# Two written-out mixer blocks, a bias without its product, and an earlier modulation column

## Chip, core and metric

The kernel runs on one core of one Trainium2 chip. The metric is the device time of one execution in microseconds (us); lower is better. TensorE (PE) does the matrix products and transposes, VectorE (DVE) and ScalarE (ACT) move results out of the accumulation banks (PSUM) and do the elementwise work, GpSimd (POOL) and SyncE (SP) issue most transfers.

## The reference

256 tokens of width 1024, float32 throughout. A first block is run once:

```
mod = silu(c) @ ada_w + ada_b            # six vectors: sh1, sc1, g1, sh2, sc2, g2
h   = rmsnorm(x) * (1 + sc1) + sh1
qa, ka, va, qd, kd, vd = split(h @ w_in)
o_na  = attention(qa, ka, va) over a clamped 2-D neighbourhood, scores + na_rpb[dr, dc]
o_dil = attention(qd, kd, vd) over three dilated windows, scores - slope * distance
x = x + g1 * (concat(rmsnorm(o_na), rmsnorm(o_dil)) @ w_out)
h2 = rmsnorm(x) * (1 + sc2) + sh2
x = x + g2 * peer(h2)      # 8 heads x 16 experts per token: rows of two 16384 x 1024 tables
x = rmsnorm(x)
```

A second block is run twice, with its own weights each time:

```
z = rmsnorm(x) @ w_in_2                  # q, k, v, low-rank gate, output gates, latents
o_gla = chunked gated linear attention, normalized per head, * silu(g_gate)
o_mla = causal softmax attention from normalized latents, with rotary part, * silu(m_gate)
x = x + concat(o_gla, o_mla) @ w_out_2
```

## The kernel before

Tokens lie in two tiles of 128 rows (`xrow`, `hrow`). PE needs the transposed copy `hT` (8 pieces of 128 features by 256 tokens): PE transposes a tile into two banks, ACT copies them into `hT`. A product of one tile with a 1024 x 512 weight chunk is 8 steps, seen in the trace as 16 matmul instructions. Each engine runs its own written-out instruction order; semaphores join them. The eight banks of PSUM are given out by `plan_banks()`, a fixed list in the order in which jobs come on PE; `claim` waits until the bank's former user has been copied out, `drained` waits for one named copy.

**Front.** SP streams 2 MB weight chunks through a ring of four places (`wring`), in the order of the list `W1`, each as soon as the place's former chunk was used. The first four chunks (`ADA[0..3]`) give the columns of the first two modulation vectors: DVE sums a chunk over its 8 k-steps into `first_sums` (`ada_summed` counts finished chunks), PE multiplies the sums with a column of ones, 16 instructions a chunk (L1211). Behind the second chunk DVE writes the normalized rows (`unit_rows`), which PE transposes ("xT"). Once both column groups ("adac" 0 and 1) are out, DVE scales and shifts `hT` in place (L1656), and PE starts the q and k products of the neighbourhood heads (L1183). The later modulation chunks 4 to 11 are summed by DVE at places set in `front_schedule()` ("sum ada") and turned into rows by one product each ("ada", L1196).

**Neighbourhood bias.** Sixteen small transfers on POOL's queue fetch, for each query row, a window of the table `na_rpb` in reverse query order within each 64 queries (`na_raw`). PE multiplies with a permutation `flip` to turn the order round ("nab", 8 products), DVE subtracts the result from `na_window` (L1690). POOL then loads the dilated heads' bias (2 MB) and the gain tables.

**Heads.** `front_schedule()` interleaves 16 heads: scores "S", softmax, transposed probabilities "PT", product with v "PV", and between them the blocks of the dilated heads' projections. Then the output product, the router, and the experts: 512 gathers of 128 table rows each, issued by POOL (L730), DVE dot products against the u rows (L1882), PE accumulating the v rows (L1388, `peer_group`).

**Second block.** On PE it is a loop over two layers (L1415). In order: transposes of tile 0 ("zT"), q and k of the linear attention for it ("gqk", L1164), "c" (latents); the same for tile 1; "gv" 0; transposes of the normalized latents ("cT", L1429); gate logits "gl"; "uq" and "ukv" (L1446, L1450); "gv" 1; "keT"; "A"; state updates "U" (L1482); gate products "gg" 0, 1 and "mg" 0; "go" (L1499, L1504), which waits for the states from DVE (L2075); "mg" 1; transposes "qnT", "knT", "qrT", "krT"; four softmax heads in the order of `mla_schedule()` ("ms" scores, "mPT" transposes, "mPV" product); transposes "cT2" of the linear half inside it and of the softmax half behind it; at last the four output products "y2" (tile 0, both column halves, then tile 1), each 16 instructions. DVE adds them to `xrow`. SP reloads the ring with eight chunks a layer. One transfer writes the result.

Of the kernel before, what the change touches and what calls it, by code (L numbers as in the profile page):

```python
# [26 lines left out]
P = 128  # L27
S = 256
# [36 lines left out]
for _name, _w in (("ident", 128), ("flip", 128), ("na_window", 512), ("segment", 256), ("same_chunk", 128),  # L65
                  ("causal", 384), ("inv_freq", 32), ("iota", 16)):
    CONST[_name] = (_at, _at + _w)
    _at += _w
# [3 lines left out]
def shape_constants():  # L72
# [10 lines left out]
    put("flip", (p[:, None] // 64 == p[None, :] // 64) & (p[:, None] % 64 == 63 - p[None, :] % 64))  # L83
# [4 lines left out]
    put("na_window", np.where(inside, 0.0, NEG).reshape(P, -1))  # L88
# [49 lines left out]
def front_schedule():  # L138
# [58 lines left out]
def mla_schedule():  # L197

    out = []
    for h in range(MH + 2):  # L200
        if h < MH:
            out.append(("ms", h))
        if 1 <= h <= MH:
            out.append(("mPT", h - 1))
        if h >= 2:
            out.append(("mPV", h - 2))
        if h == MH:
            out.append(("cT2", 0))
    return out


def plan_banks():
    b = Banks()
    b.plan(("cols",))
    for t in range(NT):
        for g in range(2):
            b.plan(("xT", t, g))
    for i in range(2):
        b.plan(("adac", i))
    for job in front_schedule():  # L220
# [18 lines left out]
        elif kind in ("nab", "ada", "S", "PT"):  # L239
            b.plan(job)  # L240
# [27 lines left out]
    for t in range(NT):  # L268
        for g in range(2):
            b.plan(("zT", t, g))  # L270
        if t == 0:
            for j in range(2):
                b.plan(("gqk", j))
        b.plan(("c", t))
# [10 lines left out]
    for odd in range(2):  # L285
        b.plan(("A", odd), 6 + odd)
    for i in range(3):
        b.plan(("U", i))
    for t in range(NT):
        b.plan(("gg", t))  # L290
    for t in range(NT):
        b.plan(("mg", t))
    for odd in range(2):
        b.plan(("go", odd), 6 + odd)
    for t in range(NT):
        b.plan(("qnT", t))
        b.plan(("knT", t))
    b.plan(("qrT",))
    b.plan(("krT",))
    for kind, i in mla_schedule():  # L300
        if kind == "mPV":
            if i == 0:
                for qt in range(NT):
                    b.plan(("mo", qt), 6 + qt)
        elif kind == "cT2":
            for t in range(NT):
                b.plan(("cT2", t, 0))
        else:
            b.plan((kind, i))
    for t in range(NT):  # L310
        b.plan(("cT2", t, 1))
    for t in range(NT):
        for ch in range(2):
            b.plan(("y2", ch, t))
# [1865 lines left out]
```

## Time and profile before

| | |
|---|---|
| median of 3 runs | 1290.45 us (1287.18 to 1293.89) |
| the profiled execution | 1287.6 us, span 1285.7 us |
| PE busy | 1054.8 us (82% of the span), 3339 matmuls |
| DVE busy | 635.1 us (49%) |
| ACT busy | 271.8 us (21%) |
| POOL busy | 535.4 us (42%) |
| moved by DMA | 361.74 MB, of these 276.39 MB by the gathers |

A stretch in which PE is busy all the time is set by PE's list of products. A stretch in which the DMA share is close to 1 may be set by arrivals. Idle time of PE is read with what ended it. A busy share says nothing by itself about what a change of one stage is worth.

### The profile page before, as it was taken

The page shows a single profiled execution, that of the slowest core. Times are in us where ns is not written, and L with a number is a line of the kernel's source. Part 1 is how long each engine was busy: PE and PEld are TensorE (multiplying, and loading weights), DVE is VectorE, ACT ScalarE, POOL GpSimd, SP SyncE. Part 2 cuts the span into 40 slices and gives each one's busy share as a digit, 9 for nine tenths or more (in the row PEclk, how much of TensorE's full clock was granted, in tenths as well). Part 3 has the DMA queues.
Part 4 walks back from the last instruction along what each step waited for, and adds up shares of the span by engine and source line. Part 5 has one row for each costly group of instructions (what it writes and reads, how often), then busy time and mean ns, then how long its engine had stood idle before and what let it go on. Part 6 is the DMA issues. An engine that isn't in the chain of part 4 may idle for free.

```text
span 1285.7 us, 11353 instructions
## 1 busy us (share of the span) xinstructions
PE 1054.8 (82%) x3339; PEld 562.4 (44%) x3339; DVE 635.1 (49%) x1472; ACT 271.8 (21%) x741; POOL 535.4 (42%) x589
## 2 busy tenths in 40 slices
PE   2999999879888677666787588677778989999988
PEld 2858665735444232222332133223234645565453
DVE  6434565866664484654665564754441143202430
ACT  3012231122121120111033020110101262215230
POOL 1400001456666676666666677666672002000000
PEclk9999999979988888989888798888999999999999
DMA  9995564889999999999999999999999533133300
GB/s 343 310 342 183 179 226 179 278 325 373 347 373 366 380 347 376 358 344 375 353 372 359 380 372 365 362 355 353 379 393 319 203 131 118 39 106 131 131 0 33
DMA packets 121596, 361.74 MB, mean 281 GB/s; under 512 B 13416, under 2 KB 16240, under 8 KB 121424
## 3 DMA queue, kind: packets, MB, share of 16 engines
q0 software_dynamic: 76000, 276.39, 57.3%
q1 hardware_dynamic: 42768, 82.97, 18.1%
q10 hardware_dynamic: 2784, 1.88, 0.5%
q8 instruction: 17, 0.28, 0.1%
q14 instruction: 27, 0.22, 0.1%
HBM read 360.15 MB, written 1.05 MB: 281 GB/s over the span
## 4 chain that ended last, share of the span: by engine, by line
PE 46%; issue 20%; POOL 12%; DMA 9%; DVE 5%; ACT 4%; another core or an unknown queue 3%; DVEq 0%; POOLq 0%; SPq 0%; ACTq 0%
PE bank L1173 14%; POOL wring L730 12%; PE bank L1388 10%; PE bank L1183 7%; DMA wring<-in_peer_u,ids 5%; DMA wring<-in_peer_v,ids 3%; PE bank L1164 2%; PE bank L1230 2%; DMA wring<-in_ada_w 1%; PE bank L1244 1%; PE bank L1338 1%; PE bank L1211 1%; PE bank L1267 1%; DVE wring L1882 1%
## 5 line engine op out<-in xcount | busy, mean ns | idle before, releaser
L1882 DVE CUSTOM_DVE_ANT_0 wring<-wring,bank 128x1024 f32<-128x1024 f32 x256 | 310.9, 1218 | 243.5 <-DMA wring<-in_peer_u,ids 206.8
L1388 PE MATMUL bank<-wring,modb 128*128 128x512 f32 x512 | 262.2, 669 | 97.8 <-issue 49.8
L730 POOL DMA_INDIRECT wring<-in_peer_v,ids x256 | 242.4, 947 | 174.4 <-issue 68.8
L1388 PE MATMUL bank<-wring,R 128*128 128x512 f32 x512 | 252.7, 643 | 73.2 <-ACT R L942 26.7
L730 POOL DMA_INDIRECT wring<-in_peer_u,ids x256 | 245.4, 959 | 89.6 <-issue 84.1
L1388 PEld LDWEIGHTS bank<-wring,modb 128*128 128x128 f32 x512 | 106.5, 214 | 253.4 <-issue 214.0
L1388 PEld LDWEIGHTS bank<-wring,R 128*128 128x128 f32 x512 | 99.6, 203 | 223.7 <-issue 188.1
L1173 PE MATMUL bank<-wring,hT 128*128 128x512 f32 (+1 forms) x448 | 194.4, 592 | 0.0
L764 POOL TENSOR_SCALAR small<-small 128x2 f32<-128x2 f32 (+3 forms) x16 | 3.1, 193 | 375.5 <-ACTq L821 217.3
L1173 PEld LDWEIGHTS bank<-wring,hT 128*128 128x128 f32 x448 | 84.8, 192 | 101.4 <-issue 101.4
L935 ACT ACTIVATE small<-small 128x8 f32<-128x8 f32 x32 | 6.7, 209 | 332.3 <-issue 215.8
L1183 PE MATMUL bank<-hT,wring 128*128 128x256 f32 x320 | 74.1, 391 | 0.9 <-DVE hT L1656 0.9
L1183 PEld LDWEIGHTS bank<-hT,wring 128*128 128x128 f32 x320 | 61.8, 196 | 12.0 <-issue 3.6
L942 ACT ACTIVATE R<-const,small 128x128 f32<-128x128 f32 x128 | 39.1, 388 | 79.7 <-DVE small L1887 31.8
L942 ACT ACTIVATE modb<-const,small 128x128 f32<-128x128 f32 x128 | 39.2, 388 | 76.5 <-issue 36.2
L1606 DVE SCALAR_TENSOR_TENSOR modb<-wring,small,modb 128x512 f32<-128x512 f32 x64 | 48.1, 752 | 14.0 <-DMA wring<-in_ada_w 10.1
L1164 PE MATMUL bank<-hT,wring 128*128 128x128 f32 x256 | 29.6, 277 | 3.3 <-ACT hT L852 3.3
L1164 PEld LDWEIGHTS bank<-hT,wring 128*128 128x128 f32 x256 | 28.9, 192 | 4.3 <-ACT hT L852 2.0
L2142 DVE TENSOR_TENSOR xrow<-xrow,bank 128x512 f32<-128x512 f32 x8 | 5.5, 687 | 50.3 <-PE bank L1173 50.3
L852 ACT ACTIVATE hT<-bank 128x512 f32<-128x512 f32 x24 | 13.5, 596 | 72.3 <-PE bank L1152 63.6
L1230 PE MATMUL bank<-wring,hT 128*128 128x512 f32 x64 | 28.3, 595 | 0.3 <-ACT hT L882 0.3
L1982 DVE SCALAR_TENSOR_TENSOR R<-R,small,gains 128x128 f32<-128x128 f32 x4 | 1.4, 348 | 52.9 <-POOLq L770 52.9
(260 smaller groups left out, 986.4 us busy)
## 6 DMA issues: line engine op xcount, KB each, us to landing
wring<-in_w_in SPq DMA_DIRECT2D x14, 2048.0 KB, 10.2
wring<-in_ada_w SPq DMA_DIRECT2D x8, 2048.0 KB, 14.5
wring<-in_w_out SPq DMA_DIRECT2D x6, 2048.0 KB, 10.7
wring<-in_ada_w SPq DMA_DIRECT2D x8, 1024.0 KB, 16.4
wring<-in_peer_wq SPq DMA_DIRECT2D x2, 2048.0 KB, 8.0
wring<-in_peer_u,ids POOLq DMA_INDIRECT x256
wring<-in_peer_v,ids POOLq DMA_INDIRECT x256
wring<-in_w_in SPq DMA_DIRECT2D x2, 1792.0 KB, 14.7
```

Source lines behind the costliest of these rows:

```text
L730: pool.indirect_dma_start(dst, None, table, bass.IndirectOffsetOnAxis(index, 0)).then_inc(landed, 16)
L852: free(act.activation(hT[:, 4 * g:4 * g + 4, t * P:(t + 1) * P], quad(pb[:, :]), ACT.Copy), (kind, t, g))
L942: act.activation(diag[b][:, s, :], ident, ACT.Copy, scale=w8[:, b, s:s + 1]).then_inc(diag_ready, 1)
L1164: last = pe.matmul(pb[:, o:o + P], w[:, k, a:a + P], hT[:, k, t * P:(t + 1) * P], start=k == 0, stop=k == KD - 1)
L1173: last = pe.matmul(pb[:, 0:n], hT[:, k, t * P:(t + 1) * P], w[:, k, wcol:wcol + n], start=k == 0, stop=k == KD - 1)
L1183: last = pe.matmul(pb[:, i * S:(i + 1) * S], w[:, k, a:a + P], hT[:, k, :], start=k == 0, stop=k == KD - 1)
L1211: last = pe.matmul(pb[:, a:a + 1], first_sums[:, i, part, j * P:(j + 1) * P], ones[:, 0:1], start=part == 0, stop=part == 1)
L1230: last = pe.matmul(pb[:, :], hT[:, k, t * P:(t + 1) * P], w[:, k, :], start=k == 0, stop=k == KD - 1)
L1244: last = pe.matmul(pb[:, qt * S:(qt + 1) * S], qkT[p0:p0 + HD, qi, qt * P:(qt + 1) * P], qkT[p0:p0 + HD, ki_, :], start=True, stop=True)
L1388: last = pe.matmul(pb[half][:, :], diag[b][:, s, :], vgat[:, s, half * 512:(half + 1) * 512], start=False, stop=False, skip_group_check=True)
L1606: ins = dve.scalar_tensor_tensor(acc, w[:, k, :], csil[:, k:k + 1], before, ALU.mult, ALU.add)
L1882: dve.tensor_tensor_reduce(urow[:, s, :], urow[:, s, :], h_psum(t), 1.0, 0.0, ALU.mult, ALU.add, a8[:, b, s:s + 1]).then_inc(u_free, 1)
```

## The change

- **Modulation columns.** The columns of chunks 0 and 1 are taken on PE before the "xT" transposes, those of chunks 2 and 3 behind them.
- **Bias.** The queries of the neighbourhood heads are kept in the opposite order within each tile of 128: ACT reads the q products backwards out of PSUM (`evac_qk`) and reads the transposed outputs backwards (`evac_oT`), the transfers fill the other half of the partitions, and the window table is built reversed. DVE takes the fetched bias straight from SBUF. The eight "nab" products, the `flip` table and its load go.
- **Chunks 5 and 6.** The sum of modulation chunk 5 moves from before the v product into heads 0 and 1, its product from there to head 2; the sum of chunk 6 moves from heads 0 and 1 to heads 2 and 3, its product from head 3 to head 5.
- **Late tables.** POOL loads the dilated bias once the first tile of the v product is full, the gain tables and subkeys once the transposed probabilities of head 0 are full; both were issued right behind the last small bias transfers.
- **Second block.** PE's loop over two layers is written out. The tile-0 transposes of layer 0 move ahead of the last group of experts, those of layer 1 to before the last quarter of layer 0's output products. The other places: tile-1 transposes inside "c" 0; the last two of eight steps of "gv" 0 behind the "cT" transposes; "gg" 0 between "A" and "U"; "gg" 1 behind "U"; "mg" 1 behind the "krT" transposes. Output products are cut into halves (4 steps over the linear half of the features, 4 over the softmax half), and linear halves are set between the softmax heads. The order is written in `mla_schedule()` and some banks are named by hand. ACT copies the linear "cT2" out behind its first softmax head.
- **Output.** Three transfers (tile 0; tile 1's first and second column half) in place of one.

```diff
-    put("flip", (p[:, None] // 64 == p[None, :] // 64) & (p[:, None] % 64 == 63 - p[None, :] % 64))
...
-    put("na_window", np.where(inside, 0.0, NEG).reshape(P, -1))
+    put("na_window", np.where(inside, 0.0, NEG)[::-1].reshape(P, -1))
...
-    sums = {0: (6, 0, 4), 1: (6, 4, 8), 5: (7, 0, 4), 6: (7, 4, 8), 7: (8, 0, 4), 8: (8, 4, 8),
+    sums = {0: (5, 0, 4), 1: (5, 4, 8), 2: (6, 0, 4), 3: (6, 4, 8), 5: (7, 0, 4), 6: (7, 4, 8), 7: (8, 0, 4), 8: (8, 4, 8),
             9: (9, 0, 4), 10: (9, 4, 8), 16: (10, 0, 4), 17: (10, 4, 8)}
-    ones = {3: 6, 8: 7, 10: 8, 12: 9}
+    ones = {2: 5, 5: 6, 8: 7, 10: 8, 12: 9}
     out = [("qk", 0), ("sum ada", 4, 0, 8), ("qk", 1)] + [("nab", j) for j in range(8)]
-    out += [("sum ada", 5, 0, 8), ("v", 2), ("ada", 4), ("ada", 5)]
+    out += [("v", 2), ("ada", 4)]
...
+    return [("ms", 0), ("ms", 1), ("cT2", 0), ("mPT", 0), ("ms", 2), ("first half", 0, 0), ("mPT", 1), ("mPV", 0), ("ms", 3),
+            ("first half", 1, 0), ("mPT", 2), ("mPV", 1), ("mPT", 3), ("mPV", 2), ("mPV", 3)]
...
+            sp.wait_ge(x_ready, NT * (3 + LAYERS) - 1)
+            sp.dma_start(out[0, 0:P, :], xrow[:, 0, :]).then_inc(out_done, 16)
+            sp.wait_ge(last_half_left, 1)
+            sp.dma_start(out[0, P:S, 0:512], xrow[:, 1, 0:512]).then_inc(out_done, 16)
             sp.wait_ge(x_ready, NT * (3 + LAYERS))
-            sp.dma_start(out[0].rearrange("(t p) d -> p t d", p=P), xrow[:, :, :]).then_inc(out_done, 16)
-            sp.wait_ge(out_done, 16)
+            sp.dma_start(out[0, P:S, 512:1024], xrow[:, 1, 512:1024]).then_inc(out_done, 16)
+            sp.wait_ge(out_done, 48)
...
-                pb, qt = 64 * (r % 2), r // 2
+                pb, qt = 64 * (1 - r % 2), r // 2
...
-            for i in range(2):
-                await_full(pool, ("adac", i))
+            await_full(pool, ("v", 2, 0))
+            pool.dma_start(bias[:, 8:16, :, :].rearrange("p h t s -> p (h t s)"), dil_bias_const).then_inc(dil_landed, 16)
+            await_full(pool, ("PT", 0))
             pool.dma_start(gains[:, 0, :], final_g.partition_broadcast(P)).then_inc(fing_landed, 16)
-            pool.dma_start(bias[:, 8:16, :, :].rearrange("p h t s -> p (h t s)"), dil_bias_const).then_inc(dil_landed, 16)
...
+            def backwards(columns):
+
+                return columns[:, :, ::-1]
+
             def evac_qk(n, j):
                 pb = await_full(act, ("qk", n, j))
                 i = {0: 0, 1: 4, 3: 8, 4: 12}[n] + 2 * j
-                free(act.activation(qkT[:, i:i + 2, :].rearrange("p a b -> p (a b)"), pb[:, :], ACT.Copy,
-                                    scale=-HD ** -0.5 if n in (0, 3) else 1.0), ("qk", n, j))
+                if n == 0:
+                    free(act.activation(qkT[:, i:i + 2, :].rearrange("p a (t q) -> p (a t) q", t=NT), backwards(quad(pb[:, :])),
+                                        ACT.Copy, scale=-HD ** -0.5), ("qk", n, j))
+                else:
...
-                    free(act.activation(hT[:, 4 * g:4 * g + 4, t * P:(t + 1) * P], quad(pb[:, :]), ACT.Copy), ("oT", t, g))
+                    columns = backwards(quad(pb[:, :])) if g == 0 else quad(pb[:, :])
+                    free(act.activation(hT[:, 4 * g:4 * g + 4, t * P:(t + 1) * P], columns, ACT.Copy), ("oT", t, g))
...
+            first_columns(0)
+            first_columns(1)
+            for t in range(NT):
+                transpose_tile("xT", t, 0)
+            first_columns(2)
+            first_columns(3)
...
-                with pe.Fori(max(t * NG // 4, len(late_router()) // 2), (t + 1) * NG // 4) as m:
+                with pe.Fori(max(t * NG // 4, len(late_router()) // 2), (t + 1) * NG // 4 - t) as m:
                     for b in range(2):
                         peer_group(m * 2 + b, b, t)
+                if t == 1:
+                    peer_group(NG - 2, 0, t)
+                    transpose_tile("zT", 0, 4 * NT, 0)
+                    peer_group(NG - 1, 1, t)
                 for half in range(2):
...
+                gqk = [("gqk", j) for j in range(2)]
+                tile_products("zT", gqk, w512(0), 0, l)
+                w = w512(1)
+                rows_part(("c", 0), w, LR + CW, 0, 0, 4)
+                transpose_tile("zT", 1, l * (2 * NT) + 4 * NT, l)
+                rows_part(("c", 0), w, LR + CW, 0, 4, KD)
+                tile_products("zT", gqk, w512(0), 1, l)
+                rows_part(("c", 1), w, LR + CW, 1, 0, KD)
+                w_v = w512(2)
+                rows_part(("gv", 0), w_v, 512, 0, 0, 6)
...
+                w_gg = w512(4)
+                rows_part(("gg", 0), w_gg, 512, 0, 0, KD)
...
+                rows_part(("gg", 1), w_gg, 512, 1, 0, KD)
+                w_mg = w512(5)
+                rows_part(("mg", 0), w_mg, 512, 0, 0, KD)
...
+                rows_part(("mg", 1), w_mg, 512, 1, 0, KD)
...
+                def output_part(ch, t, half):
+                    if ch == 0:
+                        drained(pe, ("cT2", t, half), l)
+                    rows_part(("y2", ch, t), w512(6 + ch), 512, t, 4 * half, 4 * half + 4)
...
+                output_part(0, 1, 0)
                 for t in range(NT):
                     pe.wait_ge(rows_ready, l * (2 * NT) + 5 * NT + t + 1)
                     transpose_context(t, 1)
-                for t in range(NT):
-                    for g in range(2):
-                        drained(pe, ("cT2", t, g), l)
-                    for ch in range(2):
-                        w = landed2(pe, 6 + ch, l).rearrange("p (k m) -> p k m", k=KD)
-                        rows_product(("y2", ch, t), w, 512, t, l)
+                for ch in range(2):
+                    output_part(ch, 0, 1)
+                output_part(1, 1, 0)
+                output_part(0, 1, 1)
+                if not final:
+                    transpose_tile("zT", 0, (l + 1) * (2 * NT) + 4 * NT, l + 1)
+                output_part(1, 1, 1)
...
-                pb = await_full(dve, ("nab", i))
-                free(dve.tensor_tensor(bias[:, 2 * part:2 * part + 2, qt, :], bc(na_window[:, qt, :].unsqueeze(1), 2, S),
-                                       pb[:, :].rearrange("p (a b) -> p a b", a=2), ALU.subtract), ("nab", i))
+                dve.wait_ge(rpb_landed, 16 * ROWS * ROWS)
+                chain.step(dve.tensor_tensor(bias[:, 2 * part:2 * part + 2, qt, :], bc(na_window[:, qt, :].unsqueeze(1), 2, S),
+                                             na_raw[qt][:, 2 * part:2 * part + 2, :], ALU.subtract))
```

## Rows read from the trace of the kernel before

**Rows 1.** Windows by stage: length, busy time (instructions) by engine, clock, DMA share, GB/s.
```profile
41.00:94.00 53.00, 52.91 (x181) 35.86 (x181) 22.31 (x44) 4.49 (x8) 14.38 (x22) 1.00 0.98 313
94.00:165.00 71.00, 71.00 (x330) 52.38 (x330) 39.12 (x87) 19.70 (x57) 0.00 (x0) 1.00 0.55 201
...
272.00:988.40 716.40, 544.50 (x1176) 232.40 (x1176) 395.78 (x922) 119.31 (x326) 464.14 (x487) 0.89 0.95 361
988.40:1134.40 146.00, 137.29 (x570) 78.93 (x569) 43.31 (x100) 48.47 (x140) 13.55 (x22) 1.00 0.41 143
1134.40:1285.70 151.30, 139.02 (x565) 79.37 (x563) 38.44 (x95) 44.77 (x135) 7.43 (x10) 0.98 0.20 71
```

**Rows 2.** The chain that ended last, in the front: start, length, what.
```profile
26.75 13.46 PE bank L1211 x64
...
71.42 6.87 PE bank L1220 x16
78.28 13.73 PE bank L1173 x32
```

**Rows 3.** Timeline of the front: start, length, engine line operation, idle before it.
```profile
19.36 2.74 DVE L1639 SCALAR_TENSOR_TENSOR R<-wring,small,R 128x512 f32<-128x512 f32 x4 [1.50 <-DMA wring<-in_ada_w]
...
23.07 3.68 PE L1152 MATMUL bank<-const,hrow 128*128 128x128 f32 x16 [7.32 <-DVE hrow L1620]
...
31.32 2.74 DVE L1639 SCALAR_TENSOR_TENSOR R<-wring,small,R 128x512 f32<-128x512 f32 x4 [0.24 <-DMA wring<-in_ada_w]
...
50.73 0.60 ACT L867 ACTIVATE R<-bank 128x512 f32<-128x512 f32 x1 [4.31 <-PE bank L1183]
...
72.31 0.69 DVE L1690 TENSOR_TENSOR R<-start,bank 128x512 f32<-128x512 f32 x1 [17.38 <-PE bank L1220]
...
86.57 3.90 DVE L1606 SCALAR_TENSOR_TENSOR modb<-wring,small,modb 128x512 f32<-128x512 f32 x5 [7.56 <-DMA wring<-in_ada_w]
...
92.89 0.30 PEld L1196 LDWEIGHTS bank<-modb,gates 128*128 128x128 f32 x2 [0.85 <-DVE modb L1606]
```

**Rows 4.** Waits of PE, first layer; last row the second layer.
```profile
PE bank L1482 <- ACT R L1044: 2.4, 1, 2.4
PE bank L1528 <- DVE hrow L2136: 1.8, 2, 1.1
PE bank L1164 <- ACT hT L852: 1.7, 2, 0.9
PE bank L1548 <- ACT R L1118: 1.1, 1, 1.1
PE bank L1437 <- ACT R L1040: 1.0, 1, 1.0
PE bank L1556 <- ACT R L1126: 0.8, 1, 0.8
...
PE bank L1482 <- ACT R L1044: 0.7, 1, 0.7
```

**Rows 5.** Timeline of the first layer on PE and DVE.
```profile
990.08 1.04 PE L1152 MATMUL bank<-const,hrow 128*128 128x128 f32 x8
...
1067.76 1.25 DVE L2075 SCALAR_TENSOR_TENSOR R<-R,modb,bank 128x128 f32<-128x128 f32 x4
...
1072.59 0.38 PE L1499 MATMUL bank<-R,modb 128*128 128x128 f32 x2
```

**Rows 6.** SP's first weight issue for the block, and landing times of that line.
```profile
976.45 0.37 SPq L661 DMA_DIRECT2D wring<-in_w_in  x1
...
DMA to landing us min/median/max: 7.6/8.0/13.9
```

**Rows 7.** Windows in the second layer, columns as in Rows 1.
```profile
1177.00:1181.00 4.00, 4.00 (x8) 1.83 (x8) 2.27 (x5) 3.83 (x14) 0.00 (x0) 0.71 0.00 0
...
1250.00:1254.00 4.00, 3.36 (x8) 1.80 (x9) 0.59 (x1) 1.19 (x2) 0.00 (x0) 0.62 0.00 0
```

**Rows 8.** DMA issues: the result, KB, us from issue to landing.
```profile
out<-xrow SPq DMA_DIRECT2D x1, 1024.0 KB, 4.0
```

More of the change, by code:

```diff
@@ L267, in plan_banks @@
     b.start_layer()
-    for t in range(NT):
-        for g in range(2):
[L270 to L274, printed above, removed]
+    for g in range(2):
+        b.plan(("zT", 0, g), 4 + g)
+    for j in range(2):
+        b.plan(("gqk", j))
+    b.plan(("c", 0))
+    for g in range(2):
+        b.plan(("zT", 1, g))
+    b.plan(("c", 1))
     b.plan(("gv", 0))
@@ L286, in plan_banks @@
         b.plan(("A", odd), 6 + odd)
+    b.plan(("gg", 0))
     for i in range(3):
         b.plan(("U", i))
[L289 to L292, printed above, removed]
+    b.plan(("gg", 1))
+    b.plan(("mg", 0))
     for odd in range(2):
         b.plan(("go", odd), 6 + odd)
[L295 to L300, printed above, removed]
+    for at, job in enumerate([("qnT", 0), ("knT", 0), ("qnT", 1), ("knT", 1), ("qrT",), ("krT",)]):
+        b.plan(job, at)
+    b.plan(("mg", 1), 0)
+    for kind, *rest in mla_schedule():
         if kind == "mPV":
-            if i == 0:
+            if rest[0] == 0:
                 for qt in range(NT):
@@ L306, in plan_banks @@
             for t in range(NT):
-                b.plan(("cT2", t, 0))
-        else:
-            b.plan((kind, i))
+                b.plan(("cT2", t, 0), 3 + t)
+        elif kind == "first half":
+            b.plan(("y2", *rest), rest[0])
+        else:
+            b.plan((kind, *rest), {("ms", 0): 1, ("ms", 1): 2, ("mPT", 0): 5, ("ms", 2): 1, ("mPT", 1): 2, ("ms", 3): 3,
+                                   ("mPT", 2): 4, ("mPT", 3): 5}[(kind, *rest)])
+    b.plan(("y2", 0, 1), 2)
     for t in range(NT):
-        b.plan(("cT2", t, 1))
-    for t in range(NT):
-        for ch in range(2):
-            b.plan(("y2", ch, t))
+        b.plan(("cT2", t, 1), 4 + t)
+    b.plan(("y2", 1, 1), 3)
     b.end_layer()
@@ L1536, in _ @@
                             transpose_context(t, 0)
+                    elif kind == "first half":
+                        output_part(rest[0], rest[1], 0)
                     elif kind == "ms":
@@ L1573, in _ @@
                     transpose_context(t, 1)
[L1574 to L1579 removed]
+                for ch in range(2):
[5 more added lines that the diff above has]
+                output_part(1, 1, 1)
+            for l in range(LAYERS):
+                layer(l, l == LAYERS - 1)
         @block.vector
@@ L1719, in _ @@
                     if h == 0:
-                        for i in range(8):
-                            drained(dve, ("nab", i))
+                        chain.wait()
                     if h == 8:
@@ L2143, in layer @@
                         drained(dve, ("y2", ch, t), l)
+                        if last and t == 1 and ch == 0:
+                            dve.sem_inc(last_half_left, 1)
                     dve.sem_inc(x_ready, 1)
```

147 lines of the change are left out of this document (60 added, 87 removed).

## The prediction

> **What bounds the kernel now.** I read the stage windows first [rows 1]. The reader is to see three regimes. Up to 216 us PE sets the pace almost everywhere: in the stretch of q, k and v it is busy 52.91 of 53 us, among the heads 71.00 of 71. But the transfers are busy too in the first of these (DMA share 0.98), so a product removed there pays only if its successor's weights are there earlier. From 272 to 988 us the experts run: DMA share 0.95 at 361 GB/s, PE busy 544.50 of 716.40. That stage has its own pace, set by gathers; the change leaves it alone but for its last group, so I take its length as fixed and move it as a block. Behind it, PE is busy 137.29 of 146 us in the first layer of the second block, DMA share 0.41: products bound it, and what is left to gain is the 8.7 us in which PE stood still. The table of PE's waits [rows 4] says where those are, and the chain through the front [rows 2] names the pieces that the change touches there.
>
> **The front, part by part.** *Bias products.* The chain holds the 8 products (16 instructions) of the permutation, 6.87 us, between the k product and the v product [rows 2]. They go, and PE passes straight on: 6.9 us. What could take their place is the bias itself. DVE's subtraction takes 0.69 us each [rows 3], 8 of them 5.5 us; taken from SBUF they need only the fetched windows, which the first permutation found already there at 71.4. They now run during the v product (13.7 us) in place of behind it. An SBUF operand for a PSUM one is unknown in price; even at twice 0.69 the 11 us stay under those 13.7. I take nothing.
>
> *Reading backwards.* ACT's copy of a q bank takes 0.60 us forwards [rows 3]; no row shows a negative step. There are two for q and two for the transposed outputs. If free they cost nothing, if twice as long 0.6 us each. The q copies have the k and v products behind them, and ACT is busy 19.70 of 71 us among the heads [rows 1], so I take 0; at most 1.2 us for the second pair.
>
> *Modulation columns.* PE takes 64 instructions for the columns in 13.46 us [rows 2], 3.4 us a chunk, all behind the transposes, and ends at 40.2, though the last sum was ready at 31.32 + 2.74 = 34.06 [rows 3]. After: chunk 0 is done while DVE sums chunk 1, whose sum ends at 19.36 + 2.74 = 22.1; then its columns 3.4, the transposes 3.7 [rows 3], chunk 2's columns 3.4, together 32.6, before 34.06; then the last 3.4: 37.5. Gain 2.7 us. It is lost wholly if the first q weights land only by 40.2; no wait for them shows, so they land by then: 0 to 2.7, and I take 2.7.
>
> *Chunk 5.* PE's weight load stood 0.85 us before chunk 5's product for its sum, which DVE could begin only at 86.57, after 7.56 us of waiting for the chunk [rows 3]; other such gaps are 0.24, so 0.6 us is lost. Moved to head 2 the product is still paid, but nothing waits. Before, the first scores followed that product, at 92.89 + 1.0 = 93.9; after, with 6.9, 2.7 and 0.6 us gone and the product moved, they come at about 83, and the chunk's sum in heads 0 and 1 needs it then. The chunk is asked for once the k product is done, 2.7 us earlier than before, and 2 MB of dilated bias and the gain tables no longer stand ahead of it on the engines: I expect it in time. DVE has room: 39.12 of 71 us among the heads.
>
> *Late tables.* They wait on POOL, in front of POOL's reciprocal roots for head group 0, which come some 60 us later, and are needed from head 8 on. Their transfers now meet chunks 5 and 6 and the next weights. Cover: chunk 6 is needed only at head 2, two heads after chunk 5. No cost.
>
> Front: 6.9 + 2.7 + 0.6 = 10.2 us, bounds 6.3 and 10.2. The router and the experts begin that much earlier.
>
> **The second block.** Before, the waits were 2.4 + 1.8 + 1.7 + 1.1 + 1.0 + 0.8 = 8.8 us in the first layer; in the second the U wait is 0.7 and the other five rows repeat, 7.1 [rows 4]. The change puts PE work into each: "gg" 0, 6.9 us, before U, which waited for ACT's copy of "gv"; a quarter of "gv", 1.7 us, behind "cT"; "mg" 1 behind "krT"; linear halves of the output products, 3.5 us each, between the softmax heads and before the last transposes; products around both "zT" (two waits). Where does each stall go? *U*: what is late next is "go", which needs DVE's states, written at 1069.0; PE was at "go" at 1072.6 [rows 5]. Both count from "gl": between it and "go" PE does the same products, less the 2.4 us, while the states' chain runs as before, so 3.6 - 2.4 = 1.2 us of slack stay, no wait. *zT of layer 0* (1.04 us [rows 5]) runs while PE waits for the last gathers; it is saved besides. What is late next is the first weight chunk, asked for at 976.45 and landing at most 13.9 us later, at 990.35 [rows 6], where PE is ready at 990.08: 0.3 us comes back. *Softmax*: "mPT" of head 3 and its "mPV" now stand close, and ACT's copy of the last context tile (0.6 us) has only one transpose group over it; the trace of before has neither wait, so I bound each by 0 and one DVE or ACT copy, 0.7 us, and take 0.4: 0.8 a layer, 1.6 together. "mg" 1 now lies between copies and exponentials on ACT, but PE does two score products meanwhile.
>
> Sum: 8.8 + 7.1 + 1.0 - 0.3 - 1.6 = 15.0 us; bounds 7.5 (half the fills turn into waits on ACT or DVE) and 16.9.
>
> **Clock.** In the second layer the granted clock stood at 0.71 and at 0.62 in two windows of 4 us [rows 7], a mix of its two levels of 1.2 and 2.4 GHz, behind short products and waits; the work lost is 0.29 x 4 + 0.38 x 4 = 2.7 us. With the waits gone the drops may go; nothing shows that they must. Bounds 0 and 2.7, I take 1.3. The Trainium skill (TensorE: Matmul & The Clock Gate, Part 4: PE-mode transpose) says that transposes do not count as busy as products do; the change scatters transposes among products, which by that rule makes no drop more likely than a bunch of them does, but the drop behind "krT" could stay. By it the sum would lose this 1.3.
>
> **The end.** The 1 MB result took 4.0 us from issue to landing [rows 8]; the last part is now 256 KB. If the time is all size it takes 1.0, if all fixed 4.0: gain 0 to 3.0, I take 1.5. The Trainium skill (DMA: Bandwidth & Descriptors, Anatomy of one DMA) fits a fixed 2.0 us and the rest by size for POOL's path; by that estimate 1 MB takes 4.4 and 256 KB 2.6, a gain of 1.8.
>
> **Sum.** 10.2 + 15.0 + 1.3 + 1.5 = 28.0 us from the profiled execution's own 1287.6: 1259.6. That run lies 2.85 below the median shown; I add half of it: **1261 us**.
>
> **Rivals.** *A, the fills become waits.* ACT and DVE take their jobs in order, and the new PE order asks for each copy sooner; half of the block's 15.0 comes back: 1268. For it: the states are only about 1.2 us early, and exponentials now queue behind the copy of "cT2" and the gate of "mg" 1. Against: ACT is busy 48.47 of 146 us and DVE 43.31 [rows 1]. *B, arrivals bind the front.* The share of 0.98 speaks for it: weights, windows and tables together move no faster, so v's weights or chunk 5 stop PE, and at most the columns' 2.7 and some 3 us of the products are lost: 1266. Against: in this stretch PE was never idle, and 3.6 MB of tables leave it. *C, the low clock spreads.* This one ends on the other side. If the smaller pieces keep PE at its lower level of 1.2 GHz over the block's output and gate products, each product of 6.9 us costs 6.9 more. From 28.0 / 6.9, four products, on, the gain is gone; the ten such products of one layer at that level make 1261 + 69 = 1330. For it: the two windows of [rows 7]. Against: the first layer's clock was 1.00 with the same waits and transposes [rows 1], and the change takes idle out. [...]
>
> **How the numbers follow.** Forecast 0.66 (1254 to 1267 by the clock, the tail and the runs' scatter), A 0.17, B 0.09, C 0.05, of which some ends near no change, and 0.03 that an unseen wait of the gathers eats the gain. The range 1252 to 1271 takes in the forecast, B and nearly all of A, and leaves out under 0.2. A change under 0.5% (6.5 us) can't be told from none: faster 0.92, same 0.04, slower 0.04.
>
> **What would show it.** In the profile of the changed kernel: no product between k and v, the first scores near 83 instead of 94; bias subtractions during the v product; the experts' last product about 10 us earlier with a stage no longer than 716 us; PE waits of under 1.5 us a layer in the block; the last transfer landing in 2 to 3 us. Wrong would make it: PE waiting for weights of v or chunk 5, a backward copy far over 0.60 us, a wait at "go", or a granted clock near 0.5 in the layers.

## The result, and the profile after

The changed kernel takes 1251.4 us (median; 1249.0 to 1254.1), the kernel before 1293.1 on the same chip (1285.8 to 1304.0): a ratio of 0.968, interval 0.965 to 0.971. The forecast of 1261 (1252 to 1271) had the direction and, but for the clock, the mechanism; the gain came out larger, 41.7 us instead of some 29, and the time lies just under the range. The profiled execution took 1251.9 us, its span 1250.1. In the first experiments two slow runs of the kernel before (1305.3 and 1305.6 us) are left out.

Windows by stage of the changed kernel, columns as in [rows 1], whose rows these answer:

```profile
38.10:81.90 43.80, 43.80 (x163) 31.70 (x163) 15.62 (x36) 3.89 (x7) 11.53 (x17) 1.00 1.05 332
81.90:153.00 71.10, 71.10 (x328) 52.34 (x328) 44.41 (x94) 19.53 (x56) 2.90 (x5) 1.00 0.66 238
...
260.60:975.70 715.10, 541.96 (x1174) 233.68 (x1174) 395.89 (x922) 120.27 (x328) 462.51 (x487) 0.88 0.95 362
975.70:1109.10 133.40, 133.10 (x561) 77.15 (x560) 43.29 (x100) 47.73 (x139) 13.55 (x22) 1.00 0.41 139
1109.10:1250.10 141.00, 137.51 (x566) 78.44 (x564) 38.46 (x96) 44.76 (x135) 7.43 (x10) 1.00 0.25 92
```

The heads (71.1 us) and the experts (715) kept their lengths. The stretch of q, k and v went from 53 us to 43.8, the layers from 146 and 151.3 to 133.4 and 141, and PE is idle for 0.3 us of the first layer where it stood 8.7.

Timeline of the changed kernel's front; it answers [rows 2, 3]:

```profile
22.07 3.57 PE L1213 MATMUL bank<-gates,R 128*128 128x1 f32 x16 [3.34 <-DVEq L1669]
...
33.65 3.57 PE L1213 MATMUL bank<-gates,R 128*128 128x1 f32 x16 [1.29 <-DVEq L1669]
38.10 29.25 PE L1186 MATMUL bank<-hT,wring 128*128 128x256 f32 x128 [0.88 <-DVE hT L1684]
...
64.39 2.50 DVE L1718 TENSOR_TENSOR R<-na_window,hrow 128x512 f32<-128x512 f32 x4 [9.25 <-DMA R<-in_na_rpb]
66.81 2.49 DVE L1718 TENSOR_TENSOR R<-na_window,R 128x512 f32<-128x512 f32 x4
67.19 13.90 PE L1176 MATMUL bank<-wring,hT 128*128 128x512 f32 x32
80.92 1.02 PE L1199 MATMUL bank<-modb,gates 128*128 128x512 f32 x2
81.87 1.13 PE L1246 MATMUL bank<-R 64*128 64x256 f32 x4
```

The columns end at 37.2 (40.2 before), v follows k at once, the bias is taken around k's end, 0.69 us each (the records overlap a little), and the first scores come at 81.87 in place of 93.95. The backwards copies cost nothing: in this row of the groups on ACT, 597 ns is also the mean of the forward copies.

```profile
L864 ACT ACTIVATE R<-bank 128x512 f32<-128x512 f32 x2 | 1.2, 597 | 9.5 <-PE bank L1186 9.5
```

All of PE's waits in the two layers after, against the 15.8 us that [rows 4] and their repeats make, are one row of the waits (total, times, longest):

```profile
PE bank L1427 <- ACT hT L844: 0.5, 2, 0.2
```

Timeline of PE at the experts' end and at "U" (L1499) and "go" (L1513):

```profile
958.38 1.04 PE L1155 MATMUL bank<-const,hrow 128*128 128x128 f32 x8
...
977.46 7.31 PE L1167 MATMUL bank<-hT,wring 128*128 128x128 f32 x64
...
1038.77 1.09 PE L1499 MATMUL bank<-R,modb 64*64 64x128 f32 x24
1039.79 14.00 PE L1427 MATMUL bank<-wring,hT 128*128 128x512 f32 x32
1053.63 0.38 PE L1513 MATMUL bank<-R,modb 128*128 128x128 f32 x2
```

"zT" of layer 0 lies between two expert groups, "gqk" waits for no weights, and neither "U" nor "go" waits ([rows 5] has the old ones). The result's transfers, KB and us to landing, answer [rows 8]:

```profile
out<-xrow SPq DMA_DIRECT2D x1, 512.0 KB, 2.6
out<-xrow SPq DMA_DIRECT2D x2, 256.0 KB, 2.0
```

So every wait that the prediction named is gone, and the sizes are what the experiments had to explain. One yardstick serves them all: the time from the first product of "gqk" to the end of the span (the span, less where that row stands). It is 293.7 us in the profile of before (1285.7 - 992.04) and 272.6 to 272.8 in each of ten profiles that have the new block unaltered, on several chips. From the router's first product to "gqk", the experts, it ranges over 769 to 783 us whatever was edited, and that is nearly all the scatter between chips: where the kernel before took 1302 to 1304 us, that stretch was 777 to 783. Medians from different chips are therefore compared as ratios, and small effects by stretches.

### The profile page after: what moved, and what is told of

Same layout as the page of the kernel before. It is cut to its first block, busy times and chain, and to the rows that moved or that the text cites. A ratio compares the mean times of both kernels' runs of the same rounds, so it can differ in the third digit from the quotient of the medians.

```text
span 1250.1 us, 11225 instructions
## 1 busy us (share of the span) xinstructions
PE 1042.5 (83%) x3323; PEld 558.7 (45%) x3323; DVE 634.4 (51%) x1472; ACT 272.1 (22%) x741; POOL 533.9 (43%) x589
## 3 DMA queue, kind: packets, MB, share of 16 engines
HBM read 360.08 MB, written 1.05 MB: 289 GB/s over the span
## 4 chain that ended last, share of the span: by engine, by line
PE 59%; issue 15%; DMA 11%; POOL 6%; DVE 5%; another core or an unknown queue 3%; ACT 1%; DVEq 0%; SPq 0%; POOLq 0%; ACTq 0%
PE bank L1388 18%; PE bank L1427 13%; PE bank L1186 8%; POOL wring L724 6%; DMA wring<-in_peer_v,ids 5%; DMA wring<-in_peer_u,ids 5%; PE bank L1167 2%; PE bank L1176 2%; PE bank L1232 2%; DMA wring<-in_ada_w 1%; PE bank L1246 1%; PE bank L1338 1%; DVE wring L1909 1%; PE bank L1269 1%
## 5 line engine op out<-in xcount | busy, mean ns | idle before, releaser
L1388 PEld LDWEIGHTS bank<-wring,R 128*128 128x128 f32 x512 | 103.0, 207 | 216.5 <-issue 192.6
L1427 PE MATMUL bank<-wring,hT 128*128 128x512 f32 (+1 forms) x384 | 167.4, 588 | 0.5 <-ACT hT L844 0.5
L1427 PEld LDWEIGHTS bank<-wring,hT 128*128 128x128 f32 x384 | 71.1, 190 | 81.5 <-issue 80.3
L1634 DVE SCALAR_TENSOR_TENSOR modb<-wring,small,modb 128x512 f32<-128x512 f32 x64 | 48.1, 752 | 10.2 <-DMA wring<-in_ada_w 5.8
L1232 PE MATMUL bank<-wring,hT 128*128 128x512 f32 x64 | 28.3, 595 | 0.3 <-ACT hT L883 0.3
L1176 PE MATMUL bank<-wring,hT 128*128 128x512 f32 x64 | 28.2, 595 | 0.0
L1756 DVE CUSTOM_DVE_ANT_0 R<-bank,R 128x256 f32<-128x256 f32 x32 | 12.3, 422 | 27.5 <-PE bank L1246 27.3
```

Source lines behind the costliest of these rows:

```text
L1176: last = pe.matmul(pb[:, 0:n], hT[:, k, t * P:(t + 1) * P], w[:, k, wcol:wcol + n], start=k == 0, stop=k == KD - 1)
L1232: last = pe.matmul(pb[:, :], hT[:, k, t * P:(t + 1) * P], w[:, k, :], start=k == 0, stop=k == KD - 1)
L1388: last = pe.matmul(pb[half][:, :], diag[b][:, s, :], vgat[:, s, half * 512:(half + 1) * 512], start=False, stop=False, skip_group_check=True)
L1427: last = pe.matmul(pb[:, 0:n], hT[:, k, t * P:(t + 1) * P], w[:, k, wcol:wcol + n], start=k == 0, stop=k == KD - 1)
L1634: ins = dve.scalar_tensor_tensor(acc, w[:, k, :], csil[:, k:k + 1], before, ALU.mult, ALU.add)
```

## The experiments

**The two halves alone.** The first kernel has the front of the change and the old block, the second the new block, the experts' last group and the output, with the old front.

```
 front alone                               block alone
+first_columns(0); first_columns(1)       +transpose_tile("zT", 0, 4 * NT, 0)  # in the last group
-out += [("nab", j) for j in range(8)]    +rows_part(("gg", 0), ...)  # ahead of U
+await_full(pool, ("v", 2, 0))  # tables  +sp.dma_start(out[0, P:S, 0:512], ...)
```

> The kernel before with the front part of the change alone (modulation columns, bias without its product, chunks 5 and 6, late tables). The recorded forecast's terms give 10.2 us. The two traces show the experts ending 12.6 us earlier, of which 2 to 3 us (a faster first q product, the experts' own length) may be scatter. Theory 1, the front gives 10 to 13 us and adds to the block: ratio near 0.991. Rival, the front gives more than its trace shows, 18 us or more, because the median of before moved by about 40 us where the traces differ by 35.6.

> The kernel before with the second block and the output alone. The forecast's terms give 15.0 + 1.3 + 1.5 = 17.8 us; the two traces show 21.0 in the block and 2.0 behind it. Theory 1, the block is worth 23 us, ratio near 0.982, waits of PE under 0.5 us a layer and no low clock in the block. Rival, the block is worth 17 to 18 and the rest of what the traces show is chance of the clock.

Front alone: 1280.3 us beside 1292.5, ratio 0.9908 (0.987 to 0.9946), a gain of 11.9 by the ratio (7 to 16.8). Block alone: 1264.5, ratio 0.9772 (0.9735 to 0.981), 28.0 by the medians and 29.5 by the ratio. Together they make the whole; the block is worth more than stalls and tail, and more than the 23 us by which its trace is shorter from the experts' end than the profile of before. The trace of the front alone, which has the old block, shows why. In its windows (columns as in [rows 1])

```profile
1036.00:1050.00 14.00, 11.86 (x43) 6.07 (x44) 8.80 (x24) 3.56 (x8) 3.10 (x2) 0.76 0.76 286
1080.00:1100.00 20.00, 20.00 (x71) 13.67 (x70) 4.92 (x21) 5.12 (x18) 2.15 (x4) 0.57 0.38 113
```

The first of these begins with the "U" wait of 2.36 us; the second stands behind a wait of 1.05 us for the softmax heads. In it PE works for 20 us at a granted clock of 0.57, mostly its lower level: 0.43 x 20 = 8.6 us of lost work, in a layer whose clock read 1.00 in [rows 1] with the same instructions. The stretch from "gqk" to the end is 301.6 us, 7.9 longer than in the profile of before.

**Filling the old waits.** The kernel before, with products on constants whose result is overwritten, of about the length of each wait:

```
+def idle_product(job, l, n=512, times=1):
+    pb = claim(pe, job, l)
+    for _ in range(times):
+        pe.matmul(pb[:, 0:n], ident, const[:, 0:n], start=True, stop=True)
+idle_product(("U", 0), l, times=2)   # and before zT, gl, ms 0, mPT 3, cT2
```

> The kernel before with throwaway products of constants put into the waits of PE in the second block (one or two of 128 x 512 into a bank that is written anew right behind), nothing else changed: the waits stay as long, but PE is not idle in them. Theory, the waits cost the clock besides their length: the drops in the layers go, 2.7 to 3.4 us less than before in the trace and a smaller spread of the runs. Rival, the clock has no part in it: same time within 1 us, or up to 2 us slower where a throwaway product outlasts its wait.

1284.7 us (1283.3 to 1289.9), ratio 0.994 (0.9911 to 0.9969): with more work, 7.8 us faster than 1292.5 (4 to 11.5 by the ratio), and the spread shrinks from 19 us (21 runs) to 6.6 (12 runs). "gqk" to the end takes 291.4 us, 2.3 less than in the profile of before, and the windows of the two layers read 1.00:

```profile
992.10:1138.00 145.90, 144.54 (x600) 82.75 (x600) 41.66 (x98) 49.51 (x142) 14.19 (x24) 1.00 0.41 140
1138.00:1283.00 145.00, 138.91 (x557) 77.54 (x556) 37.75 (x94) 42.65 (x131) 6.79 (x9) 1.00 0.19 69
```

The old waits thus cost some 8 us of clock (4 to 11.5) at the median besides their own length, in an amount that differs between executions: against this trace 2.3 us in the profile of before and 10.2 in that of the front alone. The execution profiled before had drawn a small one. The transposes stand bunched here as before, and the clock kept its upper level.

**One wait put back, bare and filled.** In the new block "gg" 0 goes behind "U" again; then the same with fillers in the wait, first of the wrong length, then of the right one.

```
-rows_part(("gg", 0), w_gg, 512, 0, 0, KD)     # ahead of U
+for _ in range(5):                            # second and third kernel only
+    pe.matmul(pb[:, 0:512], ident, const[:, 0:512], ...)   # third: 0:256
 ... U ...
+rows_part(("gg", 0), w_gg, 512, 0, 0, KD)
```

> The changed kernel, except that the gate product gg 0 stands behind U again in both layers, so that U waits for ACT's copy of gv once more. If a short wait costs its own length and no more: 2.4 + 0.7 us as in the trace of before, so 1254.5 us. If a wait also costs clock behind it, as the run with filled waits said of the whole block: 1255.5 to 1258 us, with a granted clock under 1.00 or longer products within some 10 us behind U. If the wait was caused by its surroundings and doesn't come back: 1251.5 us.

> The changed kernel with gg 0 behind U again, as in the run before this one, but with five throwaway products of 128x512 (2.15 us) in U's wait. From the first product of the second block to the end the changed kernel takes 272.6 us by its trace, the one with the bare wait of 2.3 us in each layer 281.6: 4.6 us of wait and 4.3 more. If those 4.3 are clock that the idle time costs: the throwaway products cost what the wait cost, 4.6 us, and the 4.3 go: 277 to 277.5 us in that stretch, the clock 1.00 behind U. If the order itself (gg 0 and gg 1 in a row) costs them: 281 to 282 us.

> The changed kernel with gg 0 behind U in both layers, and five throwaway products of 128x256 in U's wait: ten instructions of 0.21 us, 2.15 us, against a wait of 2.3. From the first product of the second block to the end the changed kernel takes 272.6 to 272.7 us, with the bare wait 281.6, with a fill of 4.5 us 281.4. If idle time costs clock besides its length: 272.7 + 2 x 2.3 = 277.3 us, 4.3 less than with the bare wait. If it does not, and the order costs the rest: 281 to 282 us.

"gqk" to the end: 281.6 us bare, 281.4 with the long filler, 277.0 with the short one, 272.7 without the wait. By medians the bare wait is at 0.9709 (0.9674 to 0.9744), the long filler at 0.9719 (0.9668 to 0.9771) and the short one at 0.9704 (0.9663 to 0.9746), which the scatter of the experts doesn't tell apart; the stretches, which repeat to 0.2 us, decide. PE's timeline at the bare waits:

```profile
1041.75 1.09 PE L1497 MATMUL bank<-R,modb 64*64 64x128 f32 x24 [2.31 <-ACT R L1045]
1042.77 22.56 PE L1427 MATMUL bank<-wring,hT 128*128 128x512 f32 x48
...
1180.70 1.97 PE L1497 MATMUL bank<-R,modb 64*64 64x128 f32 x24 [2.30 <-ACT R L1045]
1182.61 22.82 PE L1427 MATMUL bank<-wring,hT 128*128 128x512 f32 x48
```

and its windows behind the second of them:

```profile
1180.00:1185.00 5.00, 4.30 (x27) 2.78 (x28) 1.60 (x3) 1.73 (x2) 3.08 (x2) 0.50 1.05 397
1185.00:1190.00 5.00, 5.00 (x11) 2.19 (x10) 4.57 (x17) 0.00 (x0) 0.00 (x0) 0.84 0.82 302
```

With the short filler the same place reads

```profile
1037.31 2.43 PE L1491 MATMUL bank<-const 128*128 128x256 f32 x10
1039.68 1.09 PE L1500 MATMUL bank<-R,modb 64*64 64x128 f32 x24
1040.70 20.87 PE L1427 MATMUL bank<-wring,hT 128*128 128x512 f32 x48
```

The 48 instructions behind "U" take 20.87 us when PE had work ahead of them, in all six filled places (both layers of the two kernels with fillers and of the kernel before with filled waits). Behind bare waits of 2.3 to 2.4 us they took 22.56 and 22.82 here and 22.84 in the first layer of the front alone, but 20.87 in that kernel's second layer and in the first layer of the kernel before:

```profile
1050.86 1.09 PE L1482 MATMUL bank<-R,modb 64*64 64x128 f32 x24 [2.36 <-ACT R L1044]
1051.88 20.87 PE L1173 MATMUL bank<-wring,hT 128*128 128x512 f32 x48
```

So a bare wait can cost clock and need not: three of five did, none of the six filled ones. In the profile of the two put back, the bare waits add 8.9 us in all, of which 4.6 is idle time; the filler, of nearly the wait's length, leaves 4.3 and takes away 4.5. The idle time brings the loss; the order of the products, which is the same with and without filler, does not. The long filler missed: a product of 128x512 is two instructions of 0.43 us, so five of them took 4.56 us and ate what the clock gave back.

**The modulation columns.** First back behind the transposes; then 64 columns wide, as a test whether products of one column cause the low rate in which the next product starts.

```
+for t in range(NT): transpose_tile("xT", t, 0)   # ahead of first_columns(0)
```

> The changed kernel, except that all four chunks of modulation columns stand behind the transposes again. The prediction's reckoning: the front loses the 2.7 us that the new order was worth (3.0 by the ends of the columns in the two traces), and nothing absorbs it: 1254 to 1254.5 us, the first scores at 84.6 to 84.9 instead of 81.9. The rival, that the transfers set the front's pace and the earlier columns gained nothing of themselves: the first scores stay within 1 us of 81.9 and the time at 1251 to 1252.

Timeline of PE:

```profile
26.48 13.65 PE L1213 MATMUL bank<-gates,R 128*128 128x1 f32 x64
41.02 30.03 PE L1186 MATMUL bank<-hT,wring 128*128 128x256 f32 x128 [0.88 <-DVE hT L1684]
...
85.56 1.13 PE L1246 MATMUL bank<-R 64*128 64x256 f32 x4
```

The first scores come at 85.6, where traces of the unaltered front have 81.9 to 83.4: 2.2 to 3.7 us lost in this trace, near the 2.7 reckoned. But the old order doesn't always lose them. Block alone has it too, and its timeline reads

```profile
26.47 7.13 PE L1210 MATMUL bank<-gates,R 128*128 128x1 f32 x48
33.79 3.57 PE L1210 MATMUL bank<-gates,R 128*128 128x1 f32 x16 [0.19 <-DVEq L1668]
38.24 30.65 PE L1182 MATMUL bank<-hT,wring 128*128 128x256 f32 x128 [0.88 <-DVE hT L1683]
```

There the first three chunks' columns ran faster, PE waited for the last sum, and q began as early as in the new order (38.1 to 38.3 us); so it did, at 38.45, in the kernel before with filled waits. The new order is worth some 3 us where all the columns run at the low rate, as in the profile of before, and nothing where they do not. The median, 1258.6 (ratio 0.9649, 0.9616 to 0.9683), shows no loss; the experts would hide an effect of this size.

```
-pe.matmul(pb[:, a:a + 1], first_sums[...], ones[:, 0:1], ...)
+pe.matmul(pb[:, 64 * a:64 * a + 64], first_sums[...], ones[:, 0:64], ...)
```

> The changed kernel with 64 columns of ones in place of one in the modulation products of the front (the same numbers come 64 times). In both traces the first dozen instructions of the q product take twice as long (632 ns mean where 379 is usual). Theory, PE's clock is at its lower level because the one-column products in front hardly load it: with 64 columns the q products start at full rate, 1 to 2 us less at the first scores than the changed kernel's 81.9. Rival, the low rate is a matter of the time since PE was last idle and the first scores come no earlier, or later by what the wider products cost, up to 3 us.

1251.5 us, ratio 0.9679: no gain, first scores at 83.0, and q's first steps as slow as before. With the waits ahead of q left as they were, the width made no difference.

**The late tables.** POOL asks for them right behind the windows of "na_rpb" again.

```
-await_full(pool, ("v", 2, 0))
+for i in range(2): await_full(pool, ("adac", i))
 pool.dma_start(bias[:, 8:16, ...], dil_bias_const)
-await_full(pool, ("PT", 0))
```

> The changed kernel, except that POOL asks for the dilated bias and the gain tables right behind the windows of na_rpb again, instead of behind the v product and the first head. The prediction took the late loading at nothing: then the time stays at 1251 to 1252 us. Rival: the transfers are full in the front (DMA share 1.05 from 38 to 82 us), and 3.6 MB more ahead of v's weights and chunk 5 cost up to 3.6 MB / 332 GB/s = 10.8 us: the subtractions of the bias or the v product start late, first scores at 85 to 92, 1255 to 1262 us.

```profile
70.45 14.00 PE L1176 MATMUL bank<-wring,hT 128*128 128x512 f32 x32 [2.83 <-DMA wring<-in_w_in]
84.29 1.02 PE L1199 MATMUL bank<-modb,gates 128*128 128x512 f32 x2
85.24 1.13 PE L1246 MATMUL bank<-R 64*128 64x256 f32 x4
```

In this timeline of PE, v now waits 2.83 us for its weights, and the first scores come at 85.2 (81.9 to 83.4 unaltered). Its ratio of 0.9706 (0.9674 to 0.9738) doesn't tell this from no loss; the row does. Moving the tables is worth about 2.8 us in this trace, once the permutation's products no longer stand between k and v.

**The output in one transfer.**

```
-sp.dma_start(out[0, 0:P, :], xrow[:, 0, :])   # and two halves of tile 1
+sp.dma_start(out[0].rearrange("(t p) d -> p t d", p=P), xrow[:, :, :])
```

> The changed kernel with the result written in one transfer of 1 MB at the end, as before. From the last product's end to the end of the span the changed kernel takes 3.25 us, the kernel before 5.24. If the three transfers are what shortened it: 5.2 us here, and 2.0 us more in all. If something else in the new output order did, as the copies of the earlier tiles being done already: 3.2 to 3.6 us.

1253.8 us beside 1252.4 for the changed kernel on that chip, and "gqk" to the end 274.6 instead of 272.7: 1.96 us, as reckoned. The 1 MB lands in 4.0 us again.

**Fills in the router.** Six throwaway products before the second group of scores, four with zeros between the first expert rows.

```
+if job == ("sc", 0, 1):
+    for _ in range(6):
+        pe.matmul(pb[:, 0:256], ident, skT[...], start=True, stop=True)
```

> The changed kernel with throwaway products in PE's last two waits outside the experts' steady stage: six of 128x256 before the second group of router scores (which waits 2.6 us), and four products with zeros between the first gathered expert rows (which wait 0.3 to 1.5 us). If a wait costs clock behind it there too (granted 0.71 and 0.50 in the windows behind them), the clock stays up and the experts start 1 to 3 us earlier: 1248.5 to 1250.5 us. If the gathers alone set the pace behind the router, the clock changes and the end does not: 1251 to 1252 us. If the throwaway products come too long: 1252 to 1254 us.

Ratio 0.9682 (0.9649 to 0.9715), no gain; but the fillers missed their waits. The timeline shows the first behind its wait instead of in it, twelve steps in 4.22 us, and the products with zeros stand where PE has no wait:

```profile
240.03 4.22 PE L1362 MATMUL bank<-skT,const 128*128 128x256 f32 x12 [3.50 <-issue]
```

Whether the clock matters there stays open.

**The low rate at the front's start.** In the changed kernel the first steps of the q product start 0.43 us apart, later ones 0.21, and ahead of it PE waits 3.3, 1.3 and 0.9 us. The clock column is no help here: the first two us of q in two executions of this kernel, five instructions in each, read 1.00 in its first trace and 0.50, the lower level, in that of a later run:

```profile
38.10:40.10 2.00, 2.00 (x5) 1.64 (x6) 2.00 (x7) 0.00 (x0) 0.00 (x0) 1.00 1.06 390
38.10:40.10 2.00, 1.97 (x5) 1.64 (x6) 2.00 (x7) 0.00 (x0) 0.00 (x0) 0.50 1.04 384
```

Of the sixteen traces in which q starts at 0.43 us a step, eight read 1.00 and eight 0.50. Fillers go into those waits, at first with the last one behind the wait for q's weights, then ahead of it.

```
 def first_columns(i):
+    for _ in range((0, 7, 5, 7)[i]):
+        pe.matmul(pb[:, 256:384], ident, ident, start=True, stop=True)
     pe.wait_ge(ada_summed, i + 1)
 ...
+for _ in range(4): pe.matmul(pb[:, 0:128], ident, ident, ...)   # ahead of q's weights
```

> The changed kernel with throwaway products of 128x128 in PE's three waits ahead of the q product: 14 before the second chunk's columns (wait 3.3 us), 5 before the fourth's (1.3 us), 4 before the q product (0.9 us). In the changed kernel the first dozen q products start 0.43 us apart, later ones 0.21, so some 2.5 us are lost at half rate though the granted clock reads 1.00. If the waits before cause that, as in the second block: q products at 0.21 us from the start, first scores at 79.5 to 81 in place of 81.9 to 83.0, and the time 1 to 2 us lower. If the one-column products cause it or DVE's modulation (0.33 us a piece) sets the pace: first scores at 81.9 to 83.0 and no gain.

> The changed kernel with throwaway products of 128x128 in PE's waits for the sums (7 before the second chunk's columns, 5 before the third's, 7 before the fourth's) and 4 more ahead of the wait for q's weights. In the run with fills before, PE was rid of its low rate (columns in 1.84 us instead of 3.57), but the last filler stood behind the weights, which landed at 37.53, and the q product began only at 39.40. If PE's rate was what cost the time: the q product begins at 37.5 to 37.8 at 0.21 us a step, the first scores at 79.8 to 80.5 instead of 81.9 to 83.0, and the time 1.5 to 3 us under the changed kernel's. If the weights or DVE's modulation (0.33 us for each of 8 pieces) set the pace there: first scores at 81.5 to 82.5, and no gain that a median shows.

> The changed kernel unchanged, beside the others of this call, since the experts' stage has taken 769 to 783 us from the router's first product to the second block in the runs so far, whatever was edited. If that is scatter of the chip and the moment: front, router and second block as in its first trace (first scores 81.9 to 83.0, second block to the end 272.6 to 272.8) and only the experts' stage differs. If the edits moved it: 771 to 772 us again.

> The changed kernel unchanged, on the chip of these two: first scores at 81.9 to 83.0, second block to the end 272.6 to 272.8 us, and a median that the other two are read against. No theory expects otherwise; only the experts' stage (771 us so far for this kernel) may differ.

First try: 1253.6 us, beside 1252.4 for the changed kernel. The second chunk's columns fell from 3.57 to 1.84 us, but the weights landed at 37.53, the filler stood behind them, and q began at 39.40. Second try, PE's timeline:

```profile
34.03 1.84 PE L1215 MATMUL bank<-gates,R 128*128 128x1 f32 x16
35.74 1.14 PE L1293 MATMUL bank<-const 128*128 128x128 f32 x8
37.28 27.89 PE L1186 MATMUL bank<-hT,wring 128*128 128x256 f32 x128 [0.41 <-DVE hT L1690]
65.51 14.00 PE L1176 MATMUL bank<-wring,hT 128*128 128x512 f32 x32 [0.34 <-DMA wring<-in_w_in]
...
80.30 1.13 PE L1248 MATMUL bank<-R 64*128 64x256 f32 x4
```

q begins at 37.28, and q and k take 27.89 us, where the unaltered front needs 29.25 to 30.71; the first scores come at 80.3, where the changed kernel on that chip has 82.2. The medians are 1256.5 (1253.8 to 1259.0) and 1258.4 (1256.2 to 1261.9), the ratios 0.9646 (0.9605 to 0.9687) and 0.9665 (0.9624 to 0.9707): 1.9 us by trace and by median, though the intervals overlap. Its first scores are the earliest of the kernels tried, and v's weights, with 0.34 us, are the next wait of the front.

The two controls kept their shape: "gqk" to the end 272.7 us in both, first scores at 82.9 and 82.2, ratios 0.9669 and 0.9665. Only the experts differed (771 and 777 us).

## Why the prediction was right, and where it fell short

**The step that failed is the clock term**, "Bounds 0 and 2.7, I take 1.3". The 2.7 was read from two windows of one execution [rows 7] and used as an upper bound. The filled old waits put the term at some 8 us at the median (4 to 11.5). The same block in the front-alone kernel lost 8.6 in one 20 us window, and the bare "U" waits lost 4.3 by themselves. That the first layer's clock read 1.00 [rows 1] was luck of that execution: its first "U" wait is the same 2.36 us behind which the front alone dropped. What decides between the two isn't shown. The Trainium skill (TensorE: Matmul & The Clock Gate, Why this matters for your kernels) warns only of idle gaps that are longer than any wait of this block; the runs differ from it, as waits of 1.0 to 2.4 us were followed by the lower level, and add a price, 8.9 us for two waits of 2.3.

**The step from the profiled execution to the median** leaned the wrong way for the same reason. Half of 2.85 us was carried over to the changed kernel as if it were the chip's scatter. Part of what sets the old median above that execution is lost clock, which the change removes: the fillers gave back 2.3 us against that trace and 7.8 at the median.

**The front**, 10.2 with that as its upper bound, came out near it: the router's first product, where the front ends, stands at 215.8 to 217.8 in three traces with the old front and at 205.8 to 208.8 in nine with the new one, 10.2 between the means; by the ratio of the front alone it is 11.9 (7 to 16.8). The parts were less sure than the sum. The permutation's products gave their 6.9. The columns gave 3.0 against the profile of before (2.7 reckoned) and nothing against the two other traces of the old order. Chunk 5's wait, taken at 0.6, was 0.9 to 1.7 and is gone. What remains is PE's low rate at the start of q, whose length varies: q and k took 30.34 us before and 29.25 to 30.71 after. "Late tables: no cost" was right of the cost and missed the benefit. With the tables early, v would wait 2.83 us, so this edit lets the removal of the products pay in full; rival B was real, and the same change had removed its cause.

**The second block**, 15.0, was too careful by some 3 us. The 1.6 for softmax waits and the 0.3 for "gqk"'s weights were not needed: all that is left is 0.5, and no wait came at "go". And the 0.7 of the second layer's "U" wait was short only because the products ahead of it ran slowly in that execution [rows 7]; in the second layer of the front alone, where the clock read 1.00, it is 2.36. At the upper level the old waits are 8.8 us in each layer, so waits and "zT" make 17.6 + 1.0 less 0.5, 18.1. The fillers in the old block leave 20.3 us (1284.7 - 1264.5) to the new one: these 18.1, the 2.0 of the tail, and 0.2.

**The end**, 1.5, measured 1.96, and the last 256 KB land in 2.0 us. The Trainium skill (DMA: Bandwidth & Descriptors, Anatomy of one DMA), whose fit is for POOL's path, gave estimates of 2.6 and 4.4 us where the traces of SP's queue show 2.0 and 4.0; the gain it implied, 1.8, was nearer than the 1.5 taken.

Together, 10.2 to 11.9, 18.1, 2.0 and 7.8 make 38.1 to 39.8 us; 41.7 was measured, and the difference lies within the intervals of the runs. Rival A did not happen; the bound for one copy, 0.7 us a wait, was unneeded. Rival C had the sign of the clock wrong: with smaller pieces and no gaps the clock read 1.00 in both layers.

## What to carry to other kernels

A wait of PE of 1 to 2.4 us between products can cost more than its length: look at the products behind it in several executions, and take the spread between executions as a sign of clock lost in some of them. To learn whether a wait or an order is to blame, fill the wait with throwaway products of its length; where nothing useful fits, they may stay. A transfer moved out of the way shows its worth only together with the work that it used to hide behind, so test such edits in the changed kernel.

## What was not expected of the hardware

Two waits of 2.3 us added 8.9 us, 4.3 of them behind the waits, and the loss differs between executions (stretches of 293.7 and 301.6 us with the same block; three of five bare "U" waits of 2.3 to 2.4 us lost clock). At the start of q the profile's clock column reads 1.00 in some traces and 0.50 in others, while the same instructions start 0.43 us apart in both, and 0.21 after fillers. Reading PSUM with a step of -1 costs ACT nothing (597 ns). A subtraction with its second operand in SBUF took 0.69 us, the same as with that operand in PSUM.
